# Second layer's row norm in an order of its own, with a third of the values projected between its turnings

**Profile.** One profiled execution on the slowest core, in us unless ns is written; L12 is line 12 of the kernel. 1 busy time (PEld: TensorE's weight loads), 2 busy tenths in 40 slices (PEclk: granted clock), 3 DMA queues, 4 the chain that ended last, 5 costly groups with the idle time before them and its releaser, 6 DMA issues.

```text
span 964.9 us, 10402 instructions
## 1 busy us (share of the span) xinstructions
PE 825.6 (86%) x3928; PEld 603.3 (63%) x3928; DVE 435.7 (45%) x650; ACT 470.7 (49%) x694; POOL 401.9 (42%) x258
## 2 busy tenths in 40 slices
PE   4899998899389999997699998867898499999970
PEld 3666665578267676665577896555676366776740
DVE  1667787723455554424600003745233545454416
ACT  4446767723156566533522224856633155665621
POOL 2410000260146766631324343775650347677532
PEclk9899999899699999999599999976999599999995
DMA  8222236011759999867125222000014469999826
GB/s 294 88 79 72 101 104 235 23 44 60 274 193 337 354 375 356 340 220 303 68 88 218 88 88 87 1 1 1 23 44 160 178 268 337 363 365 366 306 80 258
DMA packets 35667, 174.58 MB, mean 181 GB/s; under 512 B 8320, under 2 KB 10016, under 8 KB 19360
## 3 DMA queue, kind: packets, MB, share of 16 engines
q1 hardware_dynamic: 23600, 152.10, 42.5%
q0 software_dynamic: 9984, 19.13, 5.7%
q10 hardware_dynamic: 2032, 2.67, 0.8%
HBM read 164.82 MB, written 24.25 MB: 196 GB/s over the span
## 4 chain that ended last, share of the span: by engine, by line
PE 70%; ACT 7%; DVE 7%; POOL 5%; DMA 5%; issue 4%; SPq 0%; DVEq 0%; POOLq 0%; ACTq 0%; PEldq 0%
PE ps L1522 35%; PE ps L1800 19%; PE ps L1708 7%; DMA ring<-in_units 3%; PE ps L1762 3%; POOL ring_low L499 1%; PE ps L1535 1%; ACT ring_high L713 1%; DMA xs_all<-xs_rows,small 1%; PE ps L1910 1%; POOL hnT_low L505 1%; PE ps L1919 1%; PE ps L1776 1%; DMA arena<-expert_rows 1%; POOL hnT L595 1%
## 5 line engine op out<-in xcount | busy, mean ns | idle before, releaser
L499 POOL TENSOR_TENSOR ring_low<-ring,ring_high 128x2048 fp32r<-128x2048 f32 (+1 forms) x17 | 76.6, 4513 | 114.5 <-ACT ring_high L713 90.7
L1522 PE MATMUL ps<-expw,hnT 128*128 128x512 f32 x256 | 115.3, 593 | 0.6 <-ACT hnT L948 0.6
L1522 PE MATMUL ps<-expw_low,ring_high 128*96 128x512 f32 (+1 forms) x256 | 105.1, 410 | 7.5 <-issue 3.7
L1522 PE MATMUL ps<-expw_low,ring_low 128*96 128x512 f32 (+1 forms) x256 | 100.6, 393 | 0.0
L1522 PE MATMUL ps<-hnT_low,ring_high 128*96 128x512 f32 (+1 forms) x256 | 100.5, 392 | 0.0
L713 ACT ACTIVATE ring_high<-ring 128x2048 fp32r<-128x2048 f32 (+1 forms) x27 | 47.9, 1784 | 84.5 <-DMA ring<-in_units 84.5
L1800 PE MATMUL ps<-ring_high,arena_low 128*128 128x512 f32 x240 | 80.8, 405 | 2.8 <-DVE arena_low L1318 2.8
L537 POOL TENSOR_TENSOR expw_low<-expw,arena_low 128x2048 fp32r<-128x2048 f32 x12 | 61.8, 5153 | 37.2 <-ACT arena_low L693 37.2
L1522 PEld LDWEIGHTS ps<-expw,hnT 128*128 128x128 f32 x256 | 46.3, 190 | 47.4 <-issue 47.2
L1800 PE MATMUL ps<-expw_low,arena_low 128*128 128x512 f32 x176 | 70.7, 402 | 0.0
L1800 PE MATMUL ps<-arena_low 128*128 128x512 f32 x192 | 65.4, 413 | 4.7 <-DVE arena_low L1318 4.7
(11 more groups left out here) (270 smaller groups left out, 1886.6 us busy)
## 6 DMA issues: line engine op xcount, KB each, us to landing
expw<-in_experts SPq DMA_DIRECT2D x76, 1024.0 KB, 9.7
ring<-in_units SPq DMA_DIRECT2D x31, 1024.0 KB, 4.8
ring<-in_experts SPq DMA_DIRECT2D x20, 1024.0 KB, 9.6
arena<-expert_rows SPq DMA_DIRECT2D x16, 512.0 KB, 7.2
xs_rows<-arena SPq DMA_DIRECT2D x8, 512.0 KB, 12.0
h<-in_x SPq DMA_DIRECT2D x4, 512.0 KB, 10.3
out<-xs_all SPq DMA_DIRECT2D x4, 512.0 KB, 2.6
bias_rows<-hnT ACTq DMA_DIRECT2D x6, 192.0 KB, 6.2
```

Source lines behind the costliest of these rows:

```text
L499: pool.tensor_tensor(part(ring_lo, n), part(ring, n), part(ring_hi, n).bitcast(F32), ALU.subtract).then_inc(unit_lo, 1)
L1522: ins = mm(dst, lhsT, rhs, start=(k == 0), stop=(k == len(pairs) - 1))
```

**Timings so far.**

| what | before |
|---|---|
| median of three runs | 966.69 us (966.21 to 969.53) |
| profiled execution, its time | 966.59 us |
| profiled execution, its span | 964.9 us |
| TensorE products busy | 825.6 us, 86% of the span |
| ScalarE busy | 470.7 us, 49% |
| VectorE busy | 435.7 us, 45% |
| GpSimd busy | 401.9 us, 42% |
| mean granted clock of TensorE | 0.923 of full speed |
| chain that ended last, by engine | PE 70%, ACT 7%, DVE 7%, POOL 5%, DMA 5%, issue 4% |

**Computes.**

```python
def rmsnorm(x, g):
    x32 = x.astype(jnp.float32)
    y = x32 * lax.rsqrt(jnp.mean(x32 * x32, axis=-1, keepdims=True) + EPS) * g.astype(jnp.float32)
    return y.astype(x.dtype)
...
    for i in range(DEPTH):
        hn = rmsnorm(h, norm_mix_g[i])
        kv = (mem_n @ w_mem_kv[i]).reshape(B, MEM_LEN, 2, MEM_HEADS, MEM_HEAD_DIM)
        ...
            proj = hn @ w_in_b[j]            # 1024 x 2560: q 768, k 768, v 768, q_mem 256
            q, k, v, q_mem = jnp.split(proj, [...], axis=-1)
            tok = diff_attention(q, k, v, ...)
        mo = memory_attention(q_mem, kv[:, :, 0], kv[:, :, 1])
        h = h + jnp.concatenate([tok, mo], axis=-1) @ w_out[i]
        h = h + hier_moe(rmsnorm(h, norm_ffn_g[i]), ...)
```

**Change tried.** The second layer's norm gets its own order on ScalarE and VectorE, and the store of the fourth memory job (now in bank 5) moves into it. The first unit of values becomes the first unit of the ring, ahead of queries and keys. TensorE projects it a tile at a time: high passes of tile 0 stand between the second and third turning, its low pass between the third and fourth, the other tiles behind the fourth. The helpers `gained` and `low_rows` are cut out of VectorE's old `norm`.

```diff
@@ ScalarE
-                split = n in (1, 3)
+                split = n == 1
...
+            def second_norm():
+
+                def square(t):
+                    act.wait_ge(c_done, t + 1)
+                    squares(3, t, lambda t: xs[:, t, :])
+
+                def scaled(t):
+                    act.wait_ge(n_rs, t + 1 + NORM_BASE[3])
+                    act.activation(xs[:, t, :], h[:, t, :], ACT.Copy, scale=rstd[:, t:t + 1]).then_inc(n_xs, 1)
+
+                square(0)
+                scaled(0)
+                second_kv_job(3)
+                square(1)
+                square(2)
+                scaled(1)
+                high_rows(3, 0)
+                scaled(2)
+                square(3)
+                high_rows(3, 1)
+                scaled(3)
+                high_rows(3, 2)
+                high_rows(3, 3)
...
-                dst, first = ((kTm, (7, 7)), (vm, (6, 7)))[j // 2]
+                dst, first = ((kTm, (7, 7)), (vm, (6, 5)))[j // 2]
...
             def b_jobs():
+                for t in range(NT):
+                    yield vB[:, t, 0:256], slice(0, 256)
...
-                for c in range(3):
+                for c in range(1, 3):
...
-                    for j in range(4):
+                    for j in range(3):
                         second_kv_job(j)
...
-            norm(3, lambda t: act.wait_ge(c_done, t + 1), lambda t: xs[:, t, :])
+            second_norm()
...
-                of_unit = NT if k >= 6 else 2
+                of_unit = NT if k == 0 or k > 6 else 2
@@ VectorE
+            def gained(n, turned, g, t):
+
+                b = 2 * (t % 2)
+                dve.wait_ge(n_tr, t + 1 + NORM_BASE[n])
+                dve.tensor_tensor(turned[:, :, t * P:(t + 1) * P],
+                                  ps[:, b:b + 2, :].rearrange("p b (k t) -> p (b k) t", k=KC // 2),
+                                  v(g).unsqueeze(2).to_broadcast([P, KC, P]), ALU.mult).then_inc(n_ev, 1)
...
+            def second_norm():
+
+                combine(0, 0)
+                mean_square(3, 0)
+                combine(0, 1)
+                combine(0, 2)
+                mean_square(3, 1)
+                gained(3, hnT, "mix1", 0)
+                mean_square(3, 2)
+                combine(0, 3)
+                gained(3, hnT, "mix1", 1)
+                mean_square(3, 3)
+                gained(3, hnT, "mix1", 2)
+                gained(3, hnT, "mix1", 3)
+                for t in (2, 3):
+                    low_rows(1, t)
...
-            norm(3, hnT, "mix1", lambda t: combine(0, t))
+            second_norm()
@@ TensorE
+            def turn_second_rows(t):
+                pe.wait_ge(n_xs, t + 1 + NORM_BASE[3])
+                if t >= 2:
+                    pe.wait_ge(n_ev, t - 1 + NORM_BASE[3])
+                turn_row(xs[:, t, :], 2 * (t % 2)).then_inc(n_tr, 1)
+
             def project_b():
...
+                def rows_high(t, w):
+
+                    pe.wait_ge(rows_hi, t + 1 + NT)
+                    for k in range(KC):
+                        x = both_of(hn, ALL, k, slice(t * P, (t + 1) * P))[0]
+                        wh, wl = both_of(w, ALL, k, ALL)
+                        mm(bank(4 + t)[:, 0:256], x, wh, start=(k == 0), stop=False)
+                        mm(bank(4 + t)[:, 0:256], x, wl, start=False, stop=False)
+
+                def rows_low(t, w):
+
+                    if t < 2:
+                        pe.wait_ge(rows_lo, 2 + t + 1)
+                    else:
+                        pe.wait_ge(last_rows_lo, t + 1)
+                    for k in range(KC):
+                        x = both_of(hn, ALL, k, slice(t * P, (t + 1) * P))[1]
+                        ins = mm(bank(4 + t)[:, 0:256], x, both_of(w, ALL, k, ALL)[0], start=False, stop=(k == KC - 1))
+                    ins.then_inc(job_mm, 1)
+                    jobs[0] += 1
+
+                turn_second_rows(0)
+                turn_second_rows(1)
+                pe.wait_ge(job_ev, jobs[0])
+                w = unit(INB)
+                rows_high(0, w)
+                turn_second_rows(2)
+                rows_low(0, w)
+                turn_second_rows(3)
+                for t in range(1, NT):
+                    rows_high(t, w)
+                    rows_low(t, w)
+                used(INB)
...
-            pe.wait_ge(job_ev, jobs[0])
+            pe.wait_ge(job_ev, jobs[0] - 1)
             pe.wait_ge(b_ev, HEADS)
             overflow(0)
-            turn_rows(3)
-            pe.wait_ge(rows_lo, 4)
-            pe.wait_ge(last_rows_lo, 4)
             diff_attention(project_b())
```

More of the change, by code:

```diff
@@ L1057, in link, with low_rows, norm @@
                 dve.wait_ge(dve_link, links[0])
-            def norm(n, turned, g, residual=None):
+            def gained(n, turned, g, t):
[4 more added lines that the diff above has]
+                                  v(g).unsqueeze(2).to_broadcast([P, KC, P]), ALU.mult).then_inc(n_ev, 1)
+            def low_rows(L, t):
+                cols = slice(t * P, (t + 1) * P)
+                dve.wait_ge(rows_hi, t + 1 + NT * L)
+                dve.tensor_tensor(hn_lo[:, :, cols], hnT[:, :, cols], hn_hi[:, :, cols].bitcast(F32), ALU.subtract
+                                  ).then_inc(last_rows_lo, 1)
+            def norm(n, turned, g):
                 nt = NORM_TILES[n]
-                if residual:
-                    residual(0)
                 for t in range(nt + 1):
-                    if residual and t + 1 < nt:
-                        residual(t + 1)
                     if t < nt:
@@ L1069, in norm @@
                     if t >= 1:
[L1070 to L1082, removed]
+                        gained(n, turned, g, t - 1)
+            def second_norm():
[13 more added lines that the diff above has]
+                    low_rows(1, t)
             def norm_ffn(L):
@@ L1454, in _ @@
             norm(1, hnT, "mix0")
+            for t in (2, 3):
+                low_rows(0, t)
             channel_vectors()
@@ L1593, in second_kv @@
             def second_kv(j):
-                kind, first, n = ((key_job, (7, 7), KV1), (value_job, (6, 7), KV1 + 1))[j // 2]
+                kind, first, n = ((key_job, (7, 7), KV1), (value_job, (6, 5), KV1 + 1))[j // 2]
                 kind(bank(first[j % 2])[:, 0:MEM], 2 - j % 2, whole_unit(n), j % 2)
@@ L1865, in columns @@
                     return passes((both_of(w, ALL, k, slice(m * P, (m + 1) * P)), both_of(hn, ALL, k, ALL)) for k in range(KC))
+                def rows_high(t, w):
[27 more added lines that the diff above has]
+                used(INB)
                 for c in range(HEADS // 2):
                     for o in range(2):
-                        w = unit(INB + 2 * c + o)
+                        n = INB + 1 + 2 * c + o
+                        w = unit(n)
                         for m in range(2):
@@ L1872, in project_b @@
                             j[0] += 1
-                        used(INB + 2 * c + o)
-                for c in range(3):
+                        used(n)
+                for c in range(1, 3):
                     w = unit(INB + 6 + c)
@@ L2022 @@
         for o in range(2):
-            put(INB + 2 * c + o, by_partition(wb[:, o * tok + c * 256:o * tok + (c + 1) * 256]))
-        put(INB + 6 + c, by_partition(wb[:, 2 * tok + c * 256:2 * tok + (c + 1) * 256]))
+            put(INB + 1 + 2 * c + o, by_partition(wb[:, o * tok + c * 256:o * tok + (c + 1) * 256]))
+        put(INB + (6 + c if c else 0), by_partition(wb[:, 2 * tok + c * 256:2 * tok + (c + 1) * 256]))
     put(QMB, by_partition(wb[:, 3 * tok:3 * tok + 256]))
```

**Outcome.** Run time went down by 1.3%.

The kernel takes 955.16 us (median of four runs, 953.21 to 956.0) against 967.81 us before on the same chip (966.21 to 969.53): a ratio of 0.9868, 95% interval 0.9852 to 0.9885, or 12.65 us off by the medians. The profiled execution after took 956.0 us, with a span of 954.3 us; its mean granted clock is 0.929 instead of 0.923.

What follows compares the result with a forecast made beforehand. The prediction took TensorE at full clock to bound all later work. Moving one of nine units into the boundary leaves eight at 478 instead of 488.1, about 10 us off, giving 956.8 us, between 954.3 and 961.0.

Steps and rivals of the forecast that it cites:

- the first tile's products begin 8 us behind the last memory product: Layer boundary: first turning near 455, second near 460, so the first value tile's products begin near 462 us.
- the eight units be left 24 us behind it: End of the moved unit: eight units are left at 478 us, where before eight were left at 488.1.
- the rows' gains and parts stay just ahead of TensorE: Later rows at the boundary: gains, high and low parts take 1 to 2.5 us each, just ahead of TensorE.
- The danger it named: Boundary: third turning delays later rows at half clock; ScalarE's fixed-order waits push the unit's end to 490, for 969 us.
- The unit ends near 478: Moved unit: tiles of 24 products, 2.9 us each, perhaps twice that at first, with two more turnings between; ends near 478.
- All later work hangs on TensorE at full clock and shifts with it: Everything behind the moved unit: bound by TensorE at full clock, it starts earlier by about 10 us.
- about 10 us off the end: Whole kernel: eight units left at 478 instead of 488.1, a gain carried to the end as about 10 us.
- 4 us come off: Layer boundary: first row's squares, no longer behind the store and second sum, start about 450.7 instead of 454.8.

**Why the prediction was right in direction and size, and where a step was off.**

**Main cause.** One unit of values moved into time in which TensorE had waited for the normed rows of layer 1. The unit is 96 products, about 11.4 us of TensorE at full clock (an estimate: 82 such products took 9.70 us elsewhere). The filling alone, that is the values projected a tile of rows at a time as the rows come, with ScalarE and VectorE in their old order, brought 954.16 us against 965.80 (ratio 0.9874); the whole change brought 955.16 against 967.81 (0.9868). The new order of ScalarE and VectorE (the first row's squares and scaling ahead of the fourth memory store and the second sum) without the filling kept 964.83 us (0.9973), and the unit of values ahead of queries and keys, but behind all rows, 966.75 us (1.0005).

| kernel | stretch, us | idle of TensorE in it, us | ratio of times |
|---|---|---|---|
| before | 34.27 | 13.66 | 1 |
| values first, behind all rows | 34.79 | 13.66 | 1.0005 |
| new order alone | 30.14 | 10.04 | 0.9973 |
| filling alone | 26.39 | 7.45 | 0.9874 |
| whole, tiles behind all four turnings | 25.36 | 6.22 | 0.9891 |
| whole change | 22.46 | 4.63 | 0.9868 |

The stretch runs from the end of the last product for the memory's keys and values to the start of the projection unit with which eight are left; a turning is the eight transposes of one tile of rows, and in the fifth kernel the tiles of values stand behind all four turnings instead of between them. The two parts nearly add up in it: 7.88 us by the filling, 4.13 us by the order, 11.81 us together.

**What was right.** The prediction had the first tile's products begin 8 us behind the last memory product and the eight units be left 24 us behind it; in the trace these were 7.0 and 22.5 us. It had the rows' gains and parts stay just ahead of TensorE from the first tile on: from 464 to 480 us the trace has TensorE busy for all but the 0.30 us at the change of unit. The danger it named, a third turning behind the first tile's products that delays the later rows at half clock, did not come: it ran in 0.9 us, and though VectorE waited 3.04 us for it, TensorE never waited for that row.

**Where terms were mis-sized: "The unit ends near 478".** The turnings counted there took 2 us each, as before. With the shorter waits three of four ran at the full 2.4 GHz (granted clock 1.00): the first in 1.09 us behind 1.58 us of idling, the last two in about 0.9 us each behind the first tile's products; the second took 1.97 us at 1.2 GHz (0.50) behind 2.75 us of idling. The figure also has all four tiles at full clock, 2.9 us each, though the prediction allowed the first one twice that: 462 us and two turnings of 2 us and four such tiles come to 477.6. In the trace the first tile took 4.4 us, 3.41 of them for its high passes at a granted clock of 0.51. So the two errors partly cancelled, and counted from the last memory product the eight units were left 1.7 us earlier than forecast. The Trainium skill, "TensorE: Matmul & The Clock Gate", section "What's actually happening", puts it as "the default state is throttled, and activity releases the throttle"; by that rule, filled waits give back clock as well, and the durations of the turnings agree (0.9 us against 1.97).

**The step that failed: "All later work hangs on TensorE at full clock and shifts with it".** The attention of layer 1 is not at full clock, nor is TensorE busy throughout: in 40 us of it the kernel before granted 0.77 of full speed, with products busy for 27.18 us. And it did not merely shift. From its first score product to the last store of the rows behind the output projection it took 158.8 us before, 158.7 us with the values first behind all rows and 159.3 us with the order alone, but 157.4 and 155.1 us in two executions of the whole change and 154.3 and 155.1 us in two of the filling alone. The profiled executions, by stage, as differences from the kernel before in us:

| kernel | up to the last memory product | stretch | eight units left | attention | behind it | span |
|---|---|---|---|---|---|---|
| whole change | +2.9 | -11.8 | -0.7 | -1.4 | +0.4 | -10.6 |
| whole change, second execution | +1.9 | -12.2 | -0.6 | -3.8 | -0.9 | -15.6 |
| filling alone | +0.1 | -7.9 | -0.6 | -4.5 | +0.9 | -12.0 |
| filling alone, second execution | +2.0 | -7.9 | -0.7 | -3.8 | 0.0 | -10.4 |
| whole, tiles behind all four turnings | +2.8 | -8.9 | -0.7 | -0.5 | -0.2 | -7.5 |
| new order alone | +1.5 | -4.1 | -0.2 | +0.5 | +0.5 | -1.8 |

So the forecast's "about 10 us off the end" came out near the 10.6 us of that profile partly by luck: the boundary gave more than forecast, the attention gave 1.4 us on top, and 2.9 us were lost in layer 0, in the products of the first two experts (16.0 us against 13.0). For the filling alone, 7.9 us of stretch stand beside 12.0 us of span, most of the rest in the attention. The windows of that stage, each counted from its first score product, in the kernel before (PEclk, the granted clock, is the third number from the end):

```profile
581.80:620.80 39.00, 34.52 (x180) 23.59 (x180) 21.08 (x32) 26.71 (x69) 19.31 (x27) 0.96 0.16 54
620.80:660.80 40.00, 27.18 (x152) 20.18 (x152) 22.34 (x51) 23.10 (x87) 26.42 (x45) 0.77 0.00 1
660.80:690.80 30.00, 24.80 (x160) 16.72 (x160) 12.80 (x23) 22.67 (x64) 14.99 (x18) 0.80 0.06 19
```

and with the filling alone:

```profile
573.40:612.40 39.00, 34.26 (x189) 23.33 (x189) 22.41 (x34) 26.61 (x69) 19.50 (x27) 1.00 0.16 54
612.40:652.40 40.00, 26.64 (x153) 19.02 (x153) 21.95 (x51) 25.03 (x94) 30.20 (x51) 0.79 0.00 1
652.40:682.40 30.00, 25.10 (x171) 17.74 (x170) 12.03 (x20) 22.65 (x58) 15.07 (x12) 0.94 0.06 19
```

At the same distance from the first score product the granted clock was 1.00, 0.79 and 0.94 instead of 0.96, 0.77 and 0.80, and 189, 153 and 171 products were done instead of 180, 152 and 160. Whether an attention that starts 7 to 11 us sooner gets more clock for that reason was not isolated: with the tiles behind the turnings it started 6.8 us sooner and took 158.4 us, in the slowest of that kernel's four executions (959.14 us); with the filling alone in its second execution it started 6.6 us sooner and took 155.1 us. One code, the whole change, differs by 2.3 us there between two executions, and each kernel without the filling was profiled once.

**A term that counted for less: "4 us come off" by the earlier first row.** In the stretch it is there (4.13 us). In the time the order alone gave 1.0 us between the medians, 2.6 us by the ratio of 0.9973, and on top of the filling 0.5 us between the medians of one chip, 953.91 against 954.41. Single executions spread more than that. In the two profiled executions of that last pair, whose other stages were nearly alike, the gain did reach the end (spans of 949.3 and 954.5 us, stretches of 22.12 and 26.39). In the order alone 1.5 us of it were lost again ahead of the boundary, where the first two experts' products of layer 0 took 15.8 us instead of 13.0; all four profiled executions with the new order had most or all of that loss, and one of four with the old order. So how much of the 4 us reaches the end in the median, and whether the order has a part in that loss, stays open.

**What to carry to other kernels.**

Where an engine that bounds the kernel waits for rows that come tile by tile, look for later work that needs one tile at a time, and move it there with waits of its own. It must be work that is split along the tiles: here the values, with the rows as weights, are, while queries and keys, as this kernel writes them with all rows as the moving side, are not. Making the chain that supplies the rows shorter is the smaller lever: it moved the stretch by 4.1 us where the filling moved it by 7.9. Judge such a change by the stretch between two fixed points as well as by the time of the whole, since the time ahead of and behind it differs by some microseconds from one execution to the next.

**What was not expected of the hardware.**

Two executions of one code had the products of the first two experts at 7.36 and 5.73 us and at 8.57 and 7.36 us; in three stretches of 5 us from 270 us on the granted clock was 0.96, 1.00 and 1.00 in the faster execution and 0.80, 0.88 and 0.78 in the slower one. The window

```profile
280.00:285.00 5.00, 5.00 (x33) 3.84 (x32) 2.58 (x3) 2.22 (x3) 3.69 (x1) 1.00 0.64 199
```

is the third of these in the faster execution, and

```profile
280.00:285.00 5.00, 5.00 (x21) 3.84 (x20) 1.97 (x1) 1.44 (x1) 3.47 (x1) 0.78 0.46 167
```

is that of the slower one: TensorE is busy for the same 5.00 us, but at a lower granted clock. (The counts of 33 and 21 products are of different work in part: the faster execution ends the second expert's products at 283.2 us and goes on with shorter ones.) The Trainium skill, "TensorE: Matmul & The Clock Gate", section "What's actually happening", calls it "run-variable" how many products run at the lower clock; these two windows agree (0.78 against 1.00).
